# A decoder layer on eight cores: the last early weight loads move from SyncE's DMA queue to GpSimd's, ahead of the expert gathers

## The chip, the cores and the metric

The kernel runs on the 8 cores of one Trainium2 chip, one program on each core with its own inputs. There is no communication between cores. The metric is the device time of the slowest core in microseconds (us), as the median of the runs of the kernel. A profile is one execution, taken on every core; its page and, unless a core is named, its rows are those of the slowest core, which is core 7.

## The reference, cut to what matters

One layer of a decoder, for 256 tokens of width 1024, in float32:

```
proj = x @ w_in            # q, k, v, low-rank q and kv, rotary key, two gates
y_A  = block-sparse causal attention; y_B = latent attention
mix  = (sigmoid(g_A) * (y_A @ W_A) + sigmoid(g_B) * (y_B @ W_B)) @ W_out
h    = LN1(alpha * x + mix)
q      = h @ peer_w_q                       # 8 heads x 2 halves x 128
s_half = q . sub_keys                       # 128 keys a half
experts, gates = top 16 of the sums of the two top-16 lists, per head
a = u_tab[experts] . h ;  w = gates * gelu(a) ;  ffn = w @ v_tab[experts]
r    = alpha * h + ffn
out  = LN2(r + sigmoid(r @ W_g + b_g) * (p @ W_p))
```

The tables `u_tab` and `v_tab` have 16384 rows of 1024 floats each. Each token takes 128 rows of each: 8 heads with 16 experts.

## The kernel before

Each core owns 32 tokens, computes keys and values for all 256, and everything else for its own 32. The weights are read whole by each core, so a core moves 78.72 MB through its 16 DMA engines. Own-token work is laid out with the 32 tokens in four groups of 32 partitions, each for a quarter of the columns (`quartered`, one column group of PE each).

There is no scheduler and no pool: the program is written out by hand, one block for each engine, with semaphores between them, and SBUF addresses are fixed (`memory`). So an engine's order is the order of its lines, and a tensor may be loaded once whatever lay at its address before is done with. `PIECES` says in how many DMAs a weight is loaded; each piece has its own semaphore (`loaded[name][i]`), which a DMA raises by 16 when all 16 DMA engines have delivered their share.

There are two DMA queues. SyncE (SP) issues all weights with the helper `load` (L300): this is q1 in the profile, "hardware_dynamic". GpSimd (POOL) issues the gathers of the expert rows (`gather`, L333), 32 of them, each 128 rows of 8 KB (u and v side by side), and behind them the rest of the last weights (L350, L352): this is q0, "software_dynamic".

SP's end of the program, in order: `w_out1`, then `pwq0` once PE has done the second gate (`gate_full` 2), then `pwq1` once PE has done both branch products (`branch_full` 2; `pwq1` lies where `w_br` lay), then two eighths of `w_ple_gate` once PE has done the mix (`mix_full`; it lies where `w_out1` lay), then the output.

`pwq0` and `pwq1` are the two halves of `peer_w_q`, each 4 MB in four pieces of 1 MB (the profile's 1024.0 KB). PE multiplies `h` by `pwq0`, takes the similarities, DVE finds the first experts (`experts_ready` 1 for eight of them, 2 for sixteen), PE does the same with `pwq1` (`pq_full` 2), and DVE names the last sixteen (`experts_ready` 3). POOL issues gathers 0 to 3 after `experts_ready` 1, gathers 4 to 7 after `pq_full` 2 as well (their slots lie where `w_k`, `w_br` and `pwq1` lay), and from gather 8 on each one waits until PE is done with the slot's last contents (`values_done`). There are 8 slots. For each gather DVE takes the dot product with `h` (L923), ACT the gelu, DVE puts the gate on a diagonal (L913), PE multiplies by the v half (L560).

In the profile's names numbers are left out, so `pwq` is `pwq0` and `pwq1`; in a program's order `pwq_56` is `pwq0`, `pwq_52` is `pwq1`, and `uv_64` to `uv_71` are the 8 slots.

Of the kernel before, what the change touches and what calls it, by code (L numbers as in the profile page):

```python
# [49 lines left out]
PLE_EARLY = 2  # L50
# [52 lines left out]
def memory(nc):  # L103
# [29 lines left out]
    for s in range(SLOTS):  # L133
# [90 lines left out]
PIECES = {"head": 2, "rows4": 1, "w_k": 2, "w_q": 1, "w_v": 2, "w_cq": 1, "w_kv_up": 1, "w_q_up": 1,  # L224
          "w_gate0": 1, "w_gate1": 1, "w_br": 2, "w_out0": 2, "w_out1": 2, "subk": 1, "pwq0": 4, "pwq1": 4, "w_ple_gate": KD,
          "w_ple_proj": HALVES * KP}
# [30 lines left out]
def program(nc, io):  # L257
    m = memory(nc)
# [14 lines left out]
    with ExitStack() as ctx:  # L273
        ps = [ctx.enter_context(nc.psum_tensor(f"bank{b}", [P, 512], F32)) for b in range(8)]
        s = {n: ctx.enter_context(nc.semaphore(n)) for n in SIGNALS}
        loaded = {n: [ctx.enter_context(nc.semaphore(f"{n}_piece{i}_in")) for i in range(count)] for n, count in PIECES.items()}
# [16 lines left out]

        @block.sync
        def _(sp):
            def load(name, pieces=None):
                steps = m[name].shape[1] // PIECES[name]
                for i in range(PIECES[name]) if pieces is None else pieces:
                    k = slice(i * steps, (i + 1) * steps)
                    sp.dma_start(m[name][:, k], io[name][:, k]).then_inc(loaded[name][i], 16)  # L300


            for i in range(PIECES["head"]):
                part = slice(HEAD_PARTS[i], HEAD_PARTS[i + 1])
                sp.dma_start(m["head"][:, part], io["head"][:, part]).then_inc(loaded["head"][i], 16)
            for name in ("rows4", "w_k", "w_q", "w_cq", "w_v", "w_kv_up", "w_q_up", "w_gate0"):
                load(name)

            sp.wait_ge(s["cq_full"], 1)
            load("w_gate1")  # L310
            load("w_out0")
            sp.wait_ge(s["v_full"], 1)
            load("w_br")
            sp.wait_ge(s["qup_full"], 1)
            sp.wait_ge(s["vm_full"], NT)
            load("subk")
            sp.wait_ge(s["gate_full"], 1)
            load("w_out1")
            sp.wait_ge(s["gate_full"], 2)
            load("pwq0")  # L320
            sp.wait_ge(s["branch_full"], 2)
            load("pwq1")
            sp.wait_ge(s["mix_full"], 1)
            load("w_ple_gate", range(PLE_EARLY))

            sp.wait_ge(s["out_ready"], 1)
            sp.dma_start(io["out"], m["y_out"][:]).then_inc(s["out_written"], 16)
            sp.wait_ge(s["out_written"], 16)

        @block.gpsimd  # L330
        def _(pool):
            def gather(dst, table, index, arrived):
                pool.indirect_dma_start(out=dst, out_offset=None, in_=table, in_offset=bass.IndirectOffsetOnAxis(ap=index, axis=0)  # L333
                                        ).then_inc(arrived, 16)


            nc.gpsimd.iota(m["steps"][:], pattern=[[-1, P]], base=0, channel_multiplier=1)
            nc.gpsimd.iota(m["count"][:], pattern=[[1, TK]], base=0, channel_multiplier=0).then_inc(s["steps_made"], 1)

            for g in range(GATHERS):  # L340
                if g in EXPERTS_FROM:
                    pool.wait_ge(s["experts_ready"], EXPERTS_FROM.index(g) + 1)
                if g >= SLOTS:
                    pool.wait_ge(s["values_done"], g - SLOTS + 1)
                else:
                    pool.wait_ge(s["pq_full"], g // (SLOTS // 2) + 1)
                gather(m[f"uv{g % SLOTS}"][:], io["uv"], m["expert"][:, g:g + 1], uv_in[g % SLOTS])

            for k in range(PLE_EARLY, KD):
                pool.dma_start(m["w_ple_gate"][:, k], io["w_ple_gate"][:, k]).then_inc(loaded["w_ple_gate"][k], 16)  # L350
            for k in range(HALVES * KP):
                pool.dma_start(m["w_ple_proj"][:, k], io["w_ple_proj"][:, k]).then_inc(loaded["w_ple_proj"][k], 16)  # L352

# [238 lines left out]
        def _(act):  # L592
# [81 lines left out]
            for e, (pq, turned, _) in enumerate(ROUTE_BANKS):  # L674
                two = slice(2 * e, 2 * e + 2)
                act.wait_ge(s["pq_full"], e + 1)
                copy(m["pq"][:, two, :].rearrange("p i d -> p (i d)"), ps[pq][:, 0:2 * DKH]).then_inc(s["pq_ready"], 1)
                act.wait_ge(s["pqT_full"], e + 1)
                copy(m["pqT"][:, two, :].rearrange("p i d -> p (i d)"), ps[turned][:, 0:2 * P]).then_inc(s["pqT_ready"], 1)
                act.wait_ge(s["hrep_full"], 2 * e + 2)  # L680
                copy(m["h_rep"][:, e * 512:(e + 1) * 512], ps[(2, 7)[e]][:, :]).then_inc(s["hrep_ready"], 1)
# [26 lines left out]
        def _(dve):  # L708
# [109 lines left out]
            def top8(pairs):  # L818

                for src, _, vals, _ in pairs:  # L820
                    dv.done(nc.vector.max(vals[:, 0:8], src))  # L821
                dv.wait(dve)
                for src, _, vals, idx in pairs:
                    dv.done(nc.vector.max_index(idx[:, 0:8], vals[:, 0:8], src))
# [229 lines left out]
```

## Time and profile before

| | |
|---|---|
| median of 3 runs | 245.53 us (245.16 to 245.73) |
| the profiled execution | 245.16 us |
| its longest core, core 7 | 243.1 us from first to last instruction (page: 243.0) |
| its other cores | 240.9 to 243.0 us |
| busy on the slowest core | PE 60%, DVE 37%, ACT 17%, POOL 19% |
| DMA | 78.72 MB in 10133 packets, mean 324 GB/s over the span |

The page cuts the span into 40 slices of some 6 us. Its row "DMA" has the mean busy share of the 16 DMA engines in tenths, its row "GB/s" what they moved. "To landing" is the time from a DMA's issue to its semaphore, so the start of an issue plus this time is when the last of the 16 shares is in. In the chain of work that ended last, a DMA's piece runs from its issue to its landing.

### The profile page before, as it was taken

The numbers are of one execution on the slowest core, as the hardware profiler recorded it, in microseconds if no ns is written. First come the engines' busy times: TensorE is split into PE (matmuls) and PEld (weight loads), VectorE is DVE, ScalarE is ACT, GpSimd is POOL, SyncE is SP. The second block draws the span as 40 slices with busy tenths as digits, with TensorE's granted clock in tenths as the row PEclk, the third lists the DMA queues.
The fourth block names the chain that finished last, engine by engine and source line by source line (L and its number), as shares of the span: only waits on it lengthen the run. The fifth ranks groups of instructions, "written<-read, shape, count | busy, mean of one in ns | idle before, by whom it ended". The sixth has DMA issues, their size and how long they took to land.

```text
span 243.0 us, 3050 instructions; the slowest of 8 cores (240.9 to 243.1 us)
## 1 busy us (share of the span) xinstructions
PE 144.6 (60%) x1253; PEld 67.2 (28%) x1253; DVE 89.2 (37%) x266; ACT 41.4 (17%) x111; POOL 47.1 (19%) x48
## 2 busy tenths in 40 slices
PE   0699999999999527787461073433333333332493
PEld 0473447544747313343120010100000000000152
DVE  3001205000023201112929894565555555545304
ACT  2006003301227503102021310000000000000304
POOL 0000000000000000000543046355535557600000
PEclk9999799999999975879755555555555555555569
DMA  6999999999999999999999999999999999999970
GB/s 180 274 333 337 334 341 353 363 351 340 321 326 352 338 341 345 340 338 356 317 331 312 341 355 328 340 343 341 351 344 349 338 343 341 340 291 319 358 285 26
DMA packets 10133, 78.72 MB, mean 324 GB/s; under 512 B 1156, under 2 KB 1284, under 8 KB 2564
## 3 DMA queue, kind: packets, MB, share of 16 engines
q1 hardware_dynamic: 4328, 40.78, 49.7%
q0 software_dynamic: 5792, 37.75, 45.7%
q8 instruction: 10, 0.16, 0.2%
q14 instruction: 3, 0.02, 0.0%
HBM read 78.39 MB, written 0.13 MB: 323 GB/s over the span
## 4 chain that ended last, share of the span: by engine, by line
DMA 62%; PE 27%; issue 4%; POOL 2%; DVE 2%; ACT 1%; SPq 1%; POOLq 0%; DVEq 0%
DMA uv<-uv_dram,expert 35%; DMA w_br<-w_br_dram 13%; PE bank L362 12%; DMA pwq<-pwq_dram 12%; PE bank L372 6%; PE bank L388 4%; DMA head<-head_dram 3%; POOL uv L333 2%; PE bank L560 2%; PE bank L394 1%; PE bank L378 1%; SPq L300 1%; DVE w_diag L913 1%; ACT L697 1%; ACT act_gelu L690 0%
## 5 line engine op out<-in xcount | busy, mean ns | idle before, releaser
L560 PE MATMUL bank<-uv,w_diag 128*32 128x256 f32 x256 | 34.4, 634 | 66.0 <-DVE w_diag L913 66.0
L333 POOL DMA_INDIRECT uv<-uv_dram,expert x32 | 41.2, 1288 | 162.5 <-DVE expert L864 116.5
L923 DVE SCALAR_TENSOR_TENSOR uv<-uv,h_rep 128x1024 f32<-128x1024 f32 x32 | 39.2, 1227 | 31.4 <-DMA uv<-uv_dram,expert 31.3
L560 PEld LDWEIGHTS bank<-uv,w_diag 128*32 128x32 f32 x256 | 6.6, 141 | 93.8 <-DVE w_diag L913 93.5
L690 ACT ACTIVATE act_gelu<-act 128x1 f32<-128x1 f32 x32 | 6.5, 204 | 82.4 <-DVE uv L923 82.4
L913 DVE TENSOR_SCALAR w_diag<-made,act_gelu,gates 128x32 f32<-128x32 f32 x32 | 13.3, 417 | 6.6 <-ACT act_gelu L690 6.5
L362 PE MATMUL bank<-w_k,head 128*128 128x512 f32 x32 | 15.7, 655 | 0.0
L388 PE MATMUL bank<-head 128*128 128x288 f32 x32 | 10.4, 497 | 8.3 <-DMA head<-head_dram 8.3
L372 PE MATMUL bank<-pwq,hT 128*32 128x256 f32 x128 | 11.6, 509 | 5.5 <-DMA pwq<-pwq_dram 5.5
L362 PE MATMUL bank<-w_v,head 128*128 128x512 f32 x32 | 13.9, 592 | 0.0
L388 PEld LDWEIGHTS bank<-head 128*128 128x128 f32 x32 | 7.5, 239 | 10.7 <-DMA head<-head_dram 8.3
L372 PE MATMUL bank<-w_br,yT 128*32 128x256 f32 x64 | 5.6, 507 | 6.5 <-DMA w_br<-w_br_dram 6.5
L362 PEld LDWEIGHTS bank<-w_k,head 128*128 128x128 f32 x32 | 6.6, 208 | 9.0 <-issue 9.0
L362 PEld LDWEIGHTS bank<-w_v,head 128*128 128x128 f32 x32 | 6.0, 190 | 7.2 <-issue 7.2
L372 PEld LDWEIGHTS bank<-pwq,hT 128*32 128x32 f32 x128 | 4.6, 137 | 11.9 <-DMA pwq<-pwq_dram 8.0
L745 DVE TENSOR_SCALAR mask<-bank,head 128x256 f32<-128x256 f32 x1 | 0.5, 484 | 20.0 <-ACT rows L594 20.0
L372 PE MATMUL bank<-w_gate,head 128*32 128x256 f32 x128 | 7.6, 380 | 0.3 <-DMA w_gate<-w_gate_dram 0.3
L767 DVE RECIPROCAL small<-small 128x1 f32<-128x1 f32 x1 | 0.2, 164 | 20.4 <-ACT small L643 20.4
L821 DVE MAX8 topv<-bank 128x8 f32<-128x128 f32 x4 | 1.0, 290 | 14.3 <-PE bank L547 14.3
L372 PE MATMUL bank<-w_ple_gate,rT 128*32 128x256 f32 x64 | 5.8, 537 | 0.4 <-ACT rT L594 0.4
L372 PEld LDWEIGHTS bank<-w_gate,head 128*32 128x32 f32 x128 | 4.8, 110 | 2.9 <-issue 1.3
L248 DVE TENSOR_TENSOR rope_tmp<-k,head 128x64 f32<-128x64 f32 x4 | 0.7, 222 | 12.9 <-ACT k L594 12.9
(217 smaller groups left out, 160.6 us busy)
## 6 DMA issues: line engine op xcount, KB each, us to landing
w_gate<-w_gate_dram SPq DMA_DIRECT2D x2, 4096.0 KB, 38.7
pwq<-pwq_dram SPq DMA_DIRECT2D x8, 1024.0 KB, 25.5
w_out<-w_out_dram SPq DMA_DIRECT2D x4, 1024.0 KB, 28.3
w_br<-w_br_dram SPq DMA_DIRECT2D x2, 2048.0 KB, 28.2
w_ple_gate<-w_ple_gate_dram POOLq DMA_DIRECT2D x6, 512.0 KB, 24.8
w_k<-w_k_dram SPq DMA_DIRECT2D x2, 1024.0 KB, 14.6
w_q<-w_q_dram SPq DMA_DIRECT2D x1, 2048.0 KB, 21.4
w_cq<-w_cq_dram SPq DMA_DIRECT2D x1, 2048.0 KB, 26.9
```

The costliest lines, as they stand in the source:

```text
L300: sp.dma_start(m[name][:, k], io[name][:, k]).then_inc(loaded[name][i], 16)
L333: pool.indirect_dma_start(out=dst, out_offset=None, in_=table, in_offset=bass.IndirectOffsetOnAxis(ap=index, axis=0)).then_inc(arrived, 16)
L362: last = nc.tensor.matmul(ps[bank + n][:, 0:cols], m["xT"][:, k, n * P:(n + 1) * P], m[name][:, k, :], start=(k == 0), stop=(k == KD - 1))
L372: last = nc.tensor.matmul(tile(bank, c, at, at + cols), stationary(k), m[name][:, begin + k, c * cols:(c + 1) * cols], start=(first and k ...
L378: return nc.tensor.transpose(ps[bank][0:width, at:at + P], x, ident)
L388: last = nc.tensor.matmul(ps[n][:, 0:CKR], m["xT"][:, k, n * P:(n + 1) * P], m["w_ckv"][:, k, :], start=(k == 0), stop=(k == KD - 1))
L394: nc.tensor.matmul(ps[4 + i][:, :], m["rows4"][:, R_SEL:R_SEL + P], m["rows4"][:, i * 512:(i + 1) * 512], start=True, stop=True).then_inc( ...
L560: last = nc.tensor.matmul(tile(7, c, 0, DQ), m["w_diag"][:, g % WE, :], m[f"uv{g % SLOTS}"][:, D + c * DQ:D + (c + 1) * DQ], start=(g == 0 ...
L690: nc.scalar.activation(m["act_gelu"][:, g:g + 1], m["act"][:, g:g + 1], ACT.Gelu).then_inc(s["gelu_ready"], 1)
L697: nc.scalar.activation(warm[:, 0:1], ident[:, 0:1], ACT.Sqrt)
L913: nc.vector.tensor_scalar(m["w_diag"][:, g % WE, :], tok, m["act_gelu"][:, g:g + 1], m["gates"][:, g:g + 1], ALU.mult, ALU.mult).then_inc( ...
L923: nc.vector.scalar_tensor_tensor(out=u, in0=u, scalar=1.0, in1=m["h_rep"][:], op0=ALU.mult, op1=ALU.mult, accum_out=m["act"][:, g:g + 1]). ...
```

## The change

SP no longer loads `pwq1` and the first two eighths of `w_ple_gate`; the argument `pieces` of `load` goes. GpSimd issues them instead, on its own queue, ahead of the gathers. It waits for both branch products, as SP did, and besides for piece 2 of `pwq0` (of pieces 0 to 3), issues the four pieces of `pwq1`, waits for the mix, issues two pieces of `w_ple_gate`, and goes on to the gathers. The pieces, their sizes, addresses and semaphores stay as they were.

```diff
-            for i in range(PIECES[name]) if pieces is None else pieces:
+            for i in range(PIECES[name]):
...
             sp.wait_ge(s["gate_full"], 2)
             load("pwq0")
-            sp.wait_ge(s["branch_full"], 2)
-            load("pwq1")
-            sp.wait_ge(s["mix_full"], 1)
-            load("w_ple_gate", range(PLE_EARLY))
...
+            def part(name, i):
+                steps = m[name].shape[1] // PIECES[name]
+                k = slice(i * steps, (i + 1) * steps)
+                pool.dma_start(m[name][:, k], io[name][:, k]).then_inc(loaded[name][i], 16)
+
+            pool.wait_ge(s["branch_full"], 2)
+            pool.wait_ge(loaded["pwq0"][PIECES["pwq0"] - 2], 16)
+            for i in range(PIECES["pwq1"]):
+                part("pwq1", i)
+            pool.wait_ge(s["mix_full"], 1)
+            for k in range(PLE_EARLY):
+                part("w_ple_gate", k)
...
             for k in range(PLE_EARLY, KD):
-                pool.dma_start(m["w_ple_gate"][:, k], io["w_ple_gate"][:, k]).then_inc(loaded["w_ple_gate"][k], 16)
+                part("w_ple_gate", k)
```

On GpSimd, from its start to its first gathers, before:

```order
L337 IOTA steps 128x128
L338 IOTA count 128x16
L333 DMA uv_64<-uv_dram,expert 128x2048
L333 DMA uv_65<-uv_dram,expert 128x2048
L333 DMA uv_66<-uv_dram,expert 128x2048
L333 DMA uv_67<-uv_dram,expert 128x2048
```

And the same place of the changed program:

```order
L333 IOTA steps 128x128
L334 IOTA count 128x16
L339 DMA pwq_52<-pwq_dram 128x2048 x4
L339 DMA w_ple_gate<-w_ple_gate_dram 128x1024 x2
L329 DMA uv_64<-uv_dram,expert 128x2048
L329 DMA uv_65<-uv_dram,expert 128x2048
```

Six direct DMAs now stand on this engine between the two iotas and the first gather.

On SyncE, the end of its order, as a difference (- before, + after):

```order
 L300 DMA w_out_62<-w_out_dram 128x2048 x2
 L300 DMA pwq_56<-pwq_dram 128x2048 x4
-L300 DMA pwq_52<-pwq_dram 128x2048 x4
-L300 DMA w_ple_gate<-w_ple_gate_dram 128x1024 x2
-L327 DMA out_dram<-y_out 128x256
+L323 DMA out_dram<-y_out 128x256
```

Those six have left SyncE, whose last load is now `pwq0`. The order of PE, DVE and ACT is the same apart from line numbers.

## Rows read from the trace of the kernel before

**Rows 1.** The page: 40 slices, the DMA queues, the chain's shares.

```profile
DMA  6999999999999999999999999999999999999970
GB/s 180 274 333 337 334 341 353 363 351 340 321 326 352 338 341 345 340 338 356 317 331 312 341 355 328 340 343 341 351 344 349 338 343 341 340 291 319 358 285 26
q1 hardware_dynamic: 4328, 40.78, 49.7%
q0 software_dynamic: 5792, 37.75, 45.7%
```

**Rows 2.** Chain of work that ended last: start us, us, what.

```profile
57.36 31.98 DMA w_br<-w_br_dram
...
94.38 28.05 DMA pwq<-pwq_dram
...
128.69 22.58 DMA uv<-uv_dram,expert
...
175.88 21.31 DMA uv<-uv_dram,expert
```

**Rows 3.** Stretches of core 7; at the end PEclk, DMA share, GB/s.

```profile
90.00:120.00 30.00, 22.80 (x230) 10.96 (x226) 8.25 (x39) 4.38 (x10) 1.81 (x2) 0.72 1.00 342
130.00:140.00 10.00, 0.00 (x0) 0.00 (x0) 8.76 (x29) 2.18 (x6) 0.00 (x0) 0.50 0.99 326
140.00:150.00 10.00, 5.52 (x44) 1.12 (x48) 7.57 (x18) 1.22 (x6) 6.36 (x5) 0.50 1.01 329
150.00:200.00 50.00, 18.73 (x144) 3.71 (x144) 28.13 (x50) 3.25 (x16) 24.44 (x18) 0.50 0.99 343
```

**Rows 4.** Tile pwq, core 7: pwq0's piece 2, then piece 3 (issue; issue to landing).

```profile
L300 SPq DMA_DIRECT2D pwq<-pwq_dram x1: 1326/1326/1326, 78.5 to 78.5; - x1
DMA to landing us min/median/max: 28.6/28.6/28.6
...
L300 SPq DMA_DIRECT2D pwq<-pwq_dram x1: 535/535/535, 79.9 to 79.9; - x1
DMA to landing us min/median/max: 30.5/30.5/30.5
```

**Rows 5.** Timeline of POOL, core 7: start us, us, instruction, idle before.

```profile
117.92 1.14 POOL L333 DMA_INDIRECT uv<-uv_dram,expert  x1 [116.76 <-DVE expert L864]
...
142.56 1.35 POOL L333 DMA_INDIRECT uv<-uv_dram,expert  x1 [12.93 <-PE bank L560]
...
205.08 3.23 POOL L350 DMA_DIRECT2D w_ple_gate<-w_ple_gate_dram  x6
```

**Rows 6.** Core 0: timeline of POOL, then DMA of 121.5:122.2 and 122.2:122.6.

```profile
119.89 1.14 POOL L333 DMA_INDIRECT uv<-uv_dram,expert  x1 [118.72 <-DVE expert L864]
...
q1 hardware_dynamic: 57, 0.22, 84.8%
...
q0 software_dynamic: 1, 0.01, 20.1%
```

**Rows 7.** Core 7, DMA of 121:122 (one queue), then of 122:123.

```profile
q1 hardware_dynamic: 82, 0.35, 95.0%
...
q0 software_dynamic: 9, 0.07, 28.4%
```

**Rows 8.** Timelines of PE and DVE, core 7.

```profile
94.83 6.32 PE L372 MATMUL bank<-w_out,mergedT 128*32 128x256 f32 x64 [0.47 <-ACT mergedT L594]
...
114.01 0.50 DVE L821 MAX8 topv<-bank 128x8 f32<-128x128 f32 x2 [9.52 <-PE bank L547]
...
144.96 1.23 DVE L923 SCALAR_TENSOR_TENSOR uv<-uv,h_rep 128x1024 f32<-128x1024 f32 x1 [0.29 <-DMA uv<-uv_dram,expert]
```

**Rows 9.** Stretches around the first gathers: core 0 (two), core 7 (one).

```profile
118.00:132.00 14.00, 6.32 (x90) 2.76 (x78) 11.94 (x56) 2.54 (x4) 7.73 (x8) 0.72 0.97 314
132.00:146.00 14.00, 4.32 (x32) 0.81 (x32) 11.31 (x28) 2.99 (x10) 3.78 (x4) 0.50 0.99 339
...
118.00:132.00 14.00, 5.63 (x58) 2.29 (x58) 9.02 (x42) 2.54 (x4) 7.64 (x8) 0.60 0.99 335
```

More of the change, by code:

```diff
@@ L295, in _, with load @@
         def _(sp):
-            def load(name, pieces=None):
+            def load(name):
                 steps = m[name].shape[1] // PIECES[name]
-                for i in range(PIECES[name]) if pieces is None else pieces:
+                for i in range(PIECES[name]):
                     k = slice(i * steps, (i + 1) * steps)
```

## The prediction

> **What bounds the kernel now.** I began with the row of DMA shares in the page [rows 1]. It stands at 9 from the second slice to the slice before the last but one, with 310 to 360 GB/s in nearly every slice: the 16 DMA engines are the bound of this kernel from its first microseconds to about 7 us before its end. The bytes are split nearly evenly over the two queues, 40.78 and 37.75 MB. What shortens the kernel must then move fewer bytes, move them at a higher rate, or fill a hole in the stream, and there is no hole to be seen.
>
> The chain of waits says the same in other words [rows 2]: it hangs on landings. The last of w_br lands at 57.36 + 31.98 = 89.34 us, the last piece of pwq1 at 94.38 + 28.05 = 122.43, gather 7 at 128.69 + 22.58 = 151.27, gather 22 at 175.88 + 21.31 = 197.19. Between the first two lie 11 transfers of 1 MB (subk, two of w_out1, four of pwq0, four of pwq1), so SyncE's queue gives 33.09 / 11 = 3.01 us a piece. Between the last two lie 15 gathers of the same size, so GpSimd's queue gives 45.92 / 15 = 3.06 us. In between, from 122.43 to 151.27, lie eight gathers and the two eighths of w_ple_gate, 9 MB in 28.84 us, which is 3.20 us each. The stretches by core 7 give 342 GB/s for q1 alone (90 to 120), 343 for q0 alone (150 to 200), and 326 and 329 from 130 to 150 [rows 3].
>
> Compute has slack here. The first dot product that waits for a gather starts at 144.96 with 0.29 us of idle time before it [rows 8]; gather 8 is issued at 142.56 [rows 5], while the gathers before it keep the engines busy until 151.27 [rows 2]. The issue of gather 8 could come 8.7 us later before the queue ran dry. A delay of PE or DVE of a microsecond or two in the routing, in either kernel, is hidden under that; beyond 8.7 us it would be paid in full.
>
> **The change, part by part.**
>
> What is removed costs nothing and gives nothing: six issues on SyncE, which then waits for the output anyway.
>
> What is moved: 4 MB of pwq1 and 1 MB of w_ple_gate, the same pieces, from q1 to q0. The place in the stream is almost the same. Before, pwq1 came right behind pwq0; now it does too. The two eighths of w_ple_gate came next, sharing the engines with the first gathers, and are wanted only after gather 31. So no landing that anybody waits for changes by the order. The price is that of 5 pieces of 1 MB on the other queue: nothing by 342 against 343 GB/s [rows 3], and 5 x (3.06 - 3.01) = 0.25 us by the landings [rows 2]. I take 0.1, nearer to the stretches, because they average over more packets and all 16 engines.
>
> POOL's own time: the trace has no direct DMA of 1 MB on POOL. Six of 512 KB with as many rows (128) take 3.23 us in all, 0.54 each [rows 5]; a gather of 1 MB takes 1.14 [rows 5]. So six issues cost between 3.2 and 6 x 1.14 = 6.8 us. They begin when piece 2 of pwq0 is in, at 78.5 + 28.6 = 107.1 us [rows 4], and end at 110.3 to 113.9. Behind them on POOL stands gather 0, which waits for the first experts until 117.92 [rows 5], so the cover is 4 to 7.6 us. Without it, each microsecond of lateness would still first eat into the backlog of the queue. The wait for the mix is over before POOL comes to it: PE's w_out ends at 94.83 + 6.32 = 101.15 [rows 8].
>
> The wait that is added: POOL issues pwq1 when pwq0's third piece has fully landed, 107.1. What is left for q1 then is its last piece, and it lands at 79.9 + 30.5 = 110.4 us [rows 4]. Before, pwq1 was issued from 92 to 94 us and stood ready behind it. Now the slowest of the 16 engines has 3.3 us of work left at the moment of the issue, and the fastest, which runs ahead of it, has less. How long is it until the first packet of q0? Core 0 shows it nearly bare: gather 0 is issued at 119.89, no packet of q0 starts from 121.5 to 122.2, one does between 122.2 and 122.6 [rows 6], so 2.3 to 2.7 us, 1.14 of it the instruction itself. On core 7 the gather is issued at 117.92 and the first packets of q0 come only after 122 [rows 5, 7], 4.1 to 5.1 us; there q1 still had a piece of pwq1 and w_ple_gate in front. In the changed kernel q1 has nothing left behind pwq0, so I take core 0's value, less the difference of the instruction (1.14 to 0.54): 1.7 to 2.7 us after 107.1, so 108.8 to 109.8. The slowest engine goes on without a hole, since 110.4 is later. The fastest ones idle for a microsecond or two. The kernel ends with the last of the 16 shares, so this costs nothing if the engines are independent, and the mean idle time of all, which I estimate at 0.5 us from the 3.3 us between two pieces, if they share one limit. I take 0.1.
>
> The Trainium skill (DMA: Bandwidth & Descriptors, section Specifications) puts the first byte at some 1 us for GpSimd's path and 0.6 us for SyncE's. By it the first packet of pwq1 would be there at 108.1, and the hole would be smaller still; no row of this trace confirms so short a time, since core 0's is 2.3 us at least.
>
> Sum: 245.16 (the profiled execution: a span of 243.1 on core 7 and 2.1 around it) + 0.1 + 0.1 = 245.36. That execution is the fastest of the three shown; against the median the same 0.2 gives 245.53 + 0.2 = **245.7 us**. Both ends of the unknown costs: 0 + 0 and 0.25 + 0.5, so 245.5 to 246.3 for this case.
>
> **The rivals.**
>
> *The hand-over leaves a hole (slower).* If the first packet of q0 comes as late after the issue as on core 7, 4.1 to 5.1 us [rows 5, 7], then it starts at 111.2 to 112.2, and even the slowest engine stands still for 0.8 to 1.8 us after 110.4. Nothing gives that back in a kernel bound by DMA: 245.5 + 1.3 = 246.8. It decides from 3.3 us between issue and first packet. Against it: core 0's 2.3 us, and that q1 is empty behind pwq0.
>
> *Two queues at once cost something, and now they are apart (faster).* While both queues have work, from 118 to 132 us, core 0 moves 314 GB/s, against 339 in the 14 us behind it [rows 9]. If the mixing did that, the changed kernel, in which gathers stand behind w_ple_gate in one queue, wins 14 x (1 - 314/339) = 1.0 us: 244.5. Against it: core 7, the slowest, has 335 in the same stretch [rows 9], with both queues at work, and falls to 326 and 329 when q0 is alone, from 130 to 150 [rows 3]. So the dip is there on core 7, but at another time, and I don't think that mixing is its cause.
>
> *GpSimd's queue is slower by more than I take (slower, but little).* A transfer counts when the slowest of 16 shares is in; if a few engines were worse on this queue, its landings would spread. With the 3.20 us a piece of the eight gathers and w_ple_gate instead of 3.01, five pieces cost 0.95 us [rows 2]; with the 3.06 of later ones 0.25. The middle of it is 0.6: 246.1. The Trainium skill (DMA: Bandwidth & Descriptors, section Latency and other measured facts) speaks for this rival: it says that engines 7 and 15 are usually slower, and suspects the descriptor rings of GpSimd's path. By that rule the trace should show q0 slower over long stretches, and its 343 against 342 GB/s [rows 3] does not.
>
> **How the numbers follow.** A difference of 0.2%, 0.5 us, is about what a measurement of this kernel can tell from none; that is 245.04 to 246.02. Chances: my forecast 0.50, of which 0.42 within 0.2%, 0.03 faster and 0.05 slower; the mixing 0.22, all faster; the hole 0.18, all slower; the slower queue 0.10, 0.08 of it slower and 0.02 within. Together faster 0.25, same 0.44, slower 0.31. The range goes from 244.4, just past the faster rival's price of 244.5, so that a third of that rival stays out (0.08), to 246.9, just past the hole at its middle price of 246.8 (about 0.09 stays out).
>
> **What the profile of the changed kernel would show.** POOL has six DMA issues from about 107.1 on, done before 114, and gather 0 still at about 118. The first packets of q0 come at 108.8 to 109.8, and the DMA share of 107 to 112 stays at 0.97 or more on core 7; were it near 0.8, the hole is there. pwq1's last piece lands at 122.4 to 122.8, q1 is silent from 110.4 to the output, w_ple_gate's two eighths are in by about 126, and gather 7 lands at 151.3 to 151.8. If gather 7 lands at 150.5 or earlier on every core, the mixing was costly. If gather 7 is on time but the end is not, the rate of the queue afterwards differs, and my step on the price of the queue was wrong. What would make the prediction wrong: a start of q0 later than 3.3 us after its issue, or a rate in 110 to 150 that differs by over 1.2% (0.5 in 40 us) from before.

## The result, and the profile after

The change makes the kernel slower. Ten runs of it have a median of 247.88 us (247.4 to 248.36), ten of the kernel before on the same chip 245.68 (245.16 to 246.58): a ratio of 1.0088, with a 95% interval of 1.0073 to 1.0102, or 2.2 us. The prediction gave 245.7, a range of 244.4 to 246.9, and "within 0.2%" as the likeliest. The way it went was one of its rivals, the hole at the hand-over, to which it had given 0.18.

The profiled execution of the changed kernel took 248.06 us; its longest core is core 2 with 246.2, and the other cores have 242.0 to 245.7. The page of core 2, its slices of DMA share and rate, and its two queues, answer to [rows 1] (the page in [rows 1] is that of core 3, whose span is 243.0 us, and not of core 7):

```profile
span 246.2 us, 3051 instructions; the slowest of 8 cores (242.0 to 246.2 us)
DMA  6999999999999999959999999999999999999960
GB/s 174 277 339 341 326 343 356 353 346 357 326 327 351 330 346 350 345 202 301 304 341 343 350 341 342 349 338 339 354 347 342 343 284 325 347 337 340 339 270 24
q0 software_dynamic: 6656, 42.99, 51.5%
q1 hardware_dynamic: 3464, 35.54, 42.7%
```

Where the row of shares had nothing but nines, there is a 5 in the 18th slice (104.6 to 110.8 us), with 202 GB/s, and behind it two slices at 301 and 304. That 5 is what this study is about. The queues show that the change did what it says: 5.24 MB have gone from q1 to q0.

The chain of waits on core 2, with start, us and what, answers to [rows 2]:

```profile
79.17 27.50 DMA pwq<-pwq_dram
106.67 0.02 issue
106.69 0.02 POOLq L342
106.71 0.61 issue
107.33 1.73 POOL pwq L339 x3
109.06 15.97 DMA pwq<-pwq_dram
...
131.04 22.18 DMA uv<-uv_dram,expert
...
178.24 21.02 DMA uv<-uv_dram,expert
```

pwq1's last piece lands at 125.03, 2.6 us later than the 122.43 of before, gather 7 at 153.22 in place of 151.27, gather 22 at 199.26 in place of 197.19. So about 2 us are lost by 125 us, and nothing behind gives them back; core 2's span is 3.1 us longer than core 7's before. The chain now runs through the new wait: landing of pwq0's piece 2, GpSimd, the landing of pwq1.

GpSimd's timeline on core 2 (start, us, instruction, idle before) answers to [rows 5]:

```profile
107.33 2.28 POOL L339 DMA_DIRECT2D pwq<-pwq_dram  x4 [106.16 <-DMA pwq<-pwq_dram]
109.58 1.07 POOL L339 DMA_DIRECT2D w_ple_gate<-w_ple_gate_dram  x2
119.00 1.00 POOL L329 DMA_INDIRECT uv<-uv_dram,expert  x1 [8.34 <-DVE expert L873]
```

The six issues take 3.35 us, 0.57 us for a 1 MB piece and 0.54 for a 512 KB one, and GpSimd is free 8.3 us before gather 0 may go. What comes late is the data. On core 2, pwq0's piece 3 (80.4 us, 29.6 to landing), pwq1's piece 0, and the packets of four short stretches, 107.5 to 108, 108.4 to 108.8, 109.4 to 110.2 and 110.2 to 110.6 (a packet is counted whole in the stretch in which it starts):

```profile
L300 SPq DMA_DIRECT2D pwq<-pwq_dram x1: 637/637/637, 80.4 to 80.4; - x1
DMA to landing us min/median/max: 29.6/29.6/29.6
...
L339 POOL DMA_DIRECT2D pwq<-pwq_dram x1: 691/691/691, 107.3 to 107.3; - x1
DMA to landing us min/median/max: 7.4/7.4/7.4
...
q1 hardware_dynamic: 19, 0.10, 47.1%
...
q1 hardware_dynamic: 2, 0.01, 5.0%
...
q1 hardware_dynamic: 1, 0.00, 0.1%
...
q0 software_dynamic: 12, 0.10, 95.6%
```

About 1 us after the landing at 106.7, half of the engines have nothing left of q1. From 109.4 to 110.2 one packet starts, and it carries no data: the last data of q1 were under way before 109.4, although the semaphore is complete only at 110.0. The first packets of q0 start after 110.2: at least 3.5 us after the landing at 106.7 and 2.9 us after the start of the issue.

Core 2 is the latest of the eight. Core 3 is the earliest: its GpSimd issue, q1 from 106.9 to 107.7, where q0 starts nothing, and q0 from 107.7 to 107.9:

```profile
106.39 2.27 POOL L339 DMA_DIRECT2D pwq<-pwq_dram  x4 [105.22 <-DMA pwq<-pwq_dram]
...
q1 hardware_dynamic: 17, 0.07, 22.3%
...
q0 software_dynamic: 9, 0.07, 253.4%
```

Read in the same way on every core (us; the idle time is the mean over the 16 engines from 104 to 120 us):

| core | piece 2 lands | issue starts | first packet of q0 | from issue to packet | idle | span |
|---|---|---|---|---|---|---|
| 0 | 106.7 | 107.4 | 109.0 | 1.6 | 2.1 | 245.5 |
| 1 | 106.6 | 107.2 | 108.6 | 1.4 | 1.6 | 243.8 |
| 2 | 106.7 | 107.3 | 110.2 | 2.9 | 2.6 | 246.2 |
| 3 | 105.7 | 106.4 | 107.8 | 1.4 | 1.0 | 242.0 |
| 4 | 106.7 | 107.3 | 108.9 | 1.6 | 1.4 | 245.7 |
| 5 | 106.6 | 107.2 | 108.6 | 1.4 | 1.6 | 243.7 |
| 6 | 106.3 | 106.9 | 108.3 | 1.4 | 1.3 | 242.8 |
| 7 | 106.7 | 107.4 | 110.0 | 2.6 | 2.2 | 244.5 |

Six cores have q0's first packet 1.4 to 1.6 us after the issue, cores 2 and 7 a microsecond or more later. And every core has the hole, also those six. For cores 0 to 7 in this order, the stretch from 104 to 120 us (the last two columns are DMA share and GB/s):

```profile
104.00:120.00 16.00, 11.18 (x121) 5.07 (x120) 6.59 (x35) 1.44 (x4) 5.91 (x9) 0.84 0.87 272
104.00:120.00 16.00, 12.29 (x132) 6.05 (x136) 6.01 (x33) 1.75 (x4) 5.29 (x9) 0.81 0.90 294
104.00:120.00 16.00, 11.08 (x109) 4.88 (x100) 4.52 (x26) 1.37 (x3) 4.32 (x7) 0.74 0.84 265
104.00:120.00 16.00, 9.83 (x124) 4.37 (x116) 7.69 (x39) 1.36 (x3) 6.91 (x10) 0.93 0.94 319
104.00:120.00 16.00, 11.43 (x112) 5.07 (x104) 4.14 (x24) 1.36 (x3) 3.89 (x7) 0.72 0.91 284
104.00:120.00 16.00, 9.94 (x116) 4.36 (x108) 7.14 (x38) 1.36 (x3) 6.33 (x10) 0.82 0.90 293
104.00:120.00 16.00, 9.91 (x123) 4.56 (x116) 7.36 (x39) 1.36 (x3) 6.49 (x10) 0.82 0.92 306
104.00:120.00 16.00, 9.56 (x120) 4.26 (x112) 6.88 (x35) 1.36 (x3) 6.24 (x9) 0.93 0.86 271
```

The mean share is 0.89, where the kernel before has 0.98 to 1.00 on every core. An engine stands still for 16 x 0.11 = 1.7 us on average; on core 2, the slowest, for 2.6 us, on core 3, the fastest at 242.0, for 1.0. The stretches of core 2 in the changed kernel, and last of the kernel before from 112 to 124:

```profile
104.00:108.00 4.00, 3.02 (x37) 1.01 (x28) 0.00 (x0) 0.00 (x0) 0.67 (x1) 0.80 0.91 317
108.00:112.00 4.00, 1.93 (x16) 0.59 (x16) 0.00 (x0) 0.00 (x0) 2.65 (x6) 0.63 0.47 164
112.00:124.00 12.00, 7.44 (x72) 3.70 (x72) 8.21 (x41) 1.37 (x3) 3.84 (x4) 0.78 0.99 297
```

```profile
112.00:124.00 12.00, 8.20 (x87) 4.00 (x86) 8.75 (x42) 0.98 (x2) 4.74 (x5) 0.78 0.99 340
```

The hole itself is the share of 0.47. Behind it there is a second thing to see: from 112 to 124 all engines are at work again, but move 297 GB/s. This too is so on every core: 285 to 315, 298 on average, against 329 to 346 and 339 before. From 124 to 136 it is the other way round, 342 on average against the 322 of the kernel before, so about half of that loss comes back.

### The profile page after: what moved, and what is told of

Same layout as the page of the kernel before. It is cut to its first block, busy times and chain, and to the rows that moved or that the text cites. A ratio compares the mean times of both kernels' runs of the same rounds, so it can differ in the third digit from the quotient of the medians.

```text
span 246.2 us, 3051 instructions; the slowest of 8 cores (242.0 to 246.2 us)
## 1 busy us (share of the span) xinstructions
PE 145.3 (59%) x1253; PEld 67.3 (27%) x1253; DVE 88.5 (36%) x266; ACT 41.2 (17%) x111; POOL 49.1 (20%) x54
## 4 chain that ended last, share of the span: by engine, by line
DMA 55%; PE 34%; issue 4%; POOL 2%; DVE 2%; ACT 1%; SPq 0%; POOLq 0%; DVEq 0%
DMA uv<-uv_dram,expert 34%; DMA pwq<-pwq_dram 18%; PE bank L371 12%; PE bank L381 9%; PE bank L397 4%; DMA head<-head_dram 3%; PE bank L569 2%; POOL uv L329 2%; PE bank L403 1%; PE bank L451 1%; PE bank L459 1%; PE bank L387 1%; POOL pwq L339 1%; DVE w_diag L922 1%; ACT L706 1%
## 5 line engine op out<-in xcount | busy, mean ns | idle before, releaser
L329 POOL DMA_INDIRECT uv<-uv_dram,expert x32 | 39.9, 1247 | 56.5 <-PE bank L569 41.2
L339 POOL DMA_DIRECT2D pwq<-pwq_dram x4 | 2.3, 589 | 106.2 <-DMA pwq<-pwq_dram 106.2
L381 PE MATMUL bank<-w_ple_gate,rT 128*32 128x256 f32 x64 | 6.3, 577 | 0.4 <-ACT rT L603 0.4
```

The source lines that it names most:

```text
L339: pool.dma_start(m[name][:, k], io[name][:, k]).then_inc(loaded[name][i], 16)
L381: last = nc.tensor.matmul(tile(bank, c, at, at + cols), stationary(k), m[name][:, begin + k, c * cols:(c + 1) * cols], start=(first and k ...
```

## The experiments

Theory one: the added wait leaves the DMA engines without work while q0 starts, and the idle time is the price. Theory two: the moved bytes are slower on GpSimd's queue. All ratios are to the kernel before, run beside each on the same chip. The chips differ: the kernel before took 245.8 us beside the repeat, the bridge and the half step, and 249.5 to 249.6 beside the other runs, so only ratios are compared.

| | ratio (95% interval) | mean DMA share, 104 to 120 us | idle, us |
|---|---|---|---|
| changed kernel | 1.0088 (1.0073 to 1.0102) | 0.89 | 1.7 |
| the same again | 1.0116 (1.0095 to 1.0137) | 0.88 | 1.9 |
| bridge: one piece of pwq1 left on SyncE | 0.9991 (0.9978 to 1.0004) | 1.00 | 0.0 |
| wait for piece 1 | 0.9990 (0.9971 to 1.0009) | 0.99 | 0.1 |
| piece 1 and a delay | 0.9998 (0.9984 to 1.0012) | 0.98 | 0.2 |
| wait for piece 3 | 1.0219 (1.0187 to 1.0251) | 0.70 | 4.9 |
| before, with the wait on SyncE | 1.0082 (1.0057 to 1.0107) | 0.93 | 1.1 |
| before, only w_ple_gate moved | 1.0016 (0.9999 to 1.0033) | | |
| no added wait | 1.0492 (1.0459 to 1.0526) | 0.99 | hole at 124 to 140 |
| before, four tiny DMAs first | 1.0073 (1.0045 to 1.0100) | | holes on two cores |
| before, eight tiny DMAs | 1.0107 (1.0070 to 1.0144) | | holes on two cores |

### The changed kernel once more

No edit.

> The changed kernel as it is, timed once more beside the two below on the same chip. Expected: a ratio of 1.007 to 1.010 to the kernel before, and from 104 to 120 us some 1.7 us of idle time as the mean over the DMA engines.

It is 1.0116 this time, a little more than expected, with 1.9 us of idle time on average and 3.2 on core 7, its slowest. The size of the loss may vary between chips; its sign doesn't. The late start of q0 is seen again, on other cores: cores 0, 2, 5 and 7 have q0's first packet 2.5 to 2.8 us after the issue and spans of 245.4 to 246.7 us, cores 1, 3, 4 and 6 have it 1.4 us after and spans of 242.8 to 244.2.

### A bridge: the same wait, one piece more on SyncE's queue

```diff
             load("pwq0")
+            sp.wait_ge(s["branch_full"], 2)
+            sp.dma_start(m["pwq1"][:, 0:2], io["pwq1"][:, 0:2]).then_inc(loaded["pwq1"][0], 16)
...
-            for i in range(PIECES["pwq1"]):
+            for i in range(1, PIECES["pwq1"]):
                 part("pwq1", i)
```

> The changed kernel, but the first of pwq1's four pieces stays on SyncE's queue, issued at branch_full as before. GpSimd issues the other three at the same moment as in the changed kernel, with the same wait, on the same queue. So q1 has one piece more (3.1 us) to bridge the start of q0. Theory of the hole: no idle time, ratio 0.999 to 1.001. Rival, that there is a cost of GpSimd's queue or of the wait besides the hole: 1.003 or more, by three quarters of the loss if it goes by the bytes.

0.9991, no difference to the kernel before. GpSimd and DMA on core 2:

```profile
108.15 1.75 POOL L341 DMA_DIRECT2D pwq<-pwq_dram  x3 [106.99 <-DMA pwq<-pwq_dram]
...
108.00:112.00 4.00, 2.28 (x31) 0.74 (x20) 0.00 (x0) 0.00 (x0) 2.78 (x5) 0.66 1.00 338
112.00:124.00 12.00, 9.20 (x92) 4.56 (x88) 7.76 (x40) 1.36 (x3) 3.61 (x4) 0.68 1.00 336
```

GpSimd waits for the same landing, issues on this core no earlier than in the changed kernel, and sends 4 of the 5 MB through q0. But q1 holds one more piece, the share from 108 to 112 is 1.00 where it was 0.47, and from 112 to 124 there are 336 GB/s where there were 297. So neither the queue nor the wait as such costs anything; that q1 runs empty does. This one run decides between the two theories, and it speaks for it that the low rate behind the hole comes with the hole and not with the bytes.

### The wait moved by one piece, either way

```diff
-            pool.wait_ge(loaded["pwq0"][PIECES["pwq0"] - 2], 16)
+            pool.wait_ge(loaded["pwq0"][1], 16)
```

> The changed kernel, but GpSimd waits for piece 1 of pwq0 in place of piece 2, so it issues pwq1 one piece (3.1 us) earlier, while q1 still has two pieces to move. Theory of the hole (in the changed kernel the DMA engines stand still for 1.7 us on average between 104 and 116 us, because q0 starts 2 to 3 us after its issue and most engines are done with q1 by then): the hole closes, idle time from 104 to 116 falls from 1.7 to under 0.3 us, first packet of q0 at about 106, and the time falls from 247.9 to about 246.2, with the rest of the loss left to something else. Rival, that the bytes themselves are slower on GpSimd's queue: the time stays at 247.5 to 248.

The idle time goes as expected, and with it the whole loss: 0.9990, not the 1.002 that I had expected to be left to something else. The first packets of q0 came at 108.2 to 110.2, not at 106, as the landings are 2 to 3 us later on this chip.

```diff
-            pool.wait_ge(loaded["pwq0"][PIECES["pwq0"] - 2], 16)
+            pool.wait_ge(loaded["pwq0"][3], 16)
```

> The changed kernel, but GpSimd waits for the last piece of pwq0, so pwq1 is issued one piece later, when q1 is empty. Theory of the hole: every microsecond of lateness is paid in full, 3.1 us more: 251.0, DMA share near 0.5 from 108 to 116. Rival, that only a fixed start-up of GpSimd's queue is paid or that slack in the gathers gives the hole back: under 249.

1.0219, which is 5.5 us, where the changed kernel lost 2.2: 3.3 us more for an issue that is one piece later. On core 0 the stretch from 112 to 116 is empty:

```profile
108.00:112.00 4.00, 3.27 (x36) 1.17 (x28) 0.00 (x0) 0.00 (x0) 0.00 (x0) 0.68 0.64 242
112.00:116.00 4.00, 2.54 (x37) 1.29 (x37) 0.00 (x0) 1.36 (x3) 2.48 (x5) 1.00 0.00 0
116.00:120.00 4.00, 1.10 (x8) 0.65 (x4) 3.58 (x22) 0.00 (x0) 0.86 (x2) 1.00 0.90 268
```

With q1 empty the two starts of q0 stand alone: on cores 0, 2, 5 and 7 its first packet comes 2.6 to 2.8 us after the issue (113.53 and 116.3 on core 0), on cores 1, 3, 4 and 6 1.4 us after (112.24 and 113.6 on core 3). The four late cores have spans of 252.1 to 253.0 us, the four others 249.5 to 250.5. Why a core is late is not known.

Nothing behind absorbs it: the price of a late issue is its lateness, from the point where the queue in front runs empty.

### Half a step

```diff
+    o = put("delay", [P, 12, TK], o, I32)
...
-            pool.wait_ge(loaded["pwq0"][PIECES["pwq0"] - 2], 16)
+            pool.wait_ge(loaded["pwq0"][1], 16)
+            for i in range(12):
+                nc.gpsimd.iota(m["delay"][:, i], pattern=[[1, TK]], base=0, channel_multiplier=0)
```

> The changed kernel, waiting for piece 1 of pwq0 and then running twelve short iotas (1 to 2 us) on GpSimd, so that the issue falls between that of the run with piece 1 and that of the changed kernel. If the slowest engine alone counted, it would be free of a hole and the ratio 1.000. If the mean idle time counts: the faster engines stand for a short while, 0.2 to 0.8 us of mean idle time, ratio 1.001 to 1.004.

The issue falls at 105.5 on core 2, where the changed kernel has 107.3, and 108 to 112 has a share of 0.94. The mean idle time is 0.2 us, and the ratio 0.9998. This doesn't part mean from slowest, since 0.2 us can't be measured here; it shows that an issue 1.8 us earlier is enough. No run gives the price of a mean idle time between 0.2 and 1 us: a kernel that was to issue when half of piece 2's shares were in gave no time.

### The wait alone, on SyncE's queue

```diff
             sp.wait_ge(s["branch_full"], 2)
+            sp.wait_ge(loaded["pwq0"][2], 16)
             load("pwq1")
```

> The kernel before, with one wait more: SyncE waits for piece 2 of pwq0 before it issues pwq1 on its own queue. It parts the wait from the queue. Theory of the hole: the wait alone opens one, but a smaller one if SyncE's queue starts sooner after its issue than GpSimd's 2 to 3 us: 0.3 to 1.0 us of idle time, 246.0 to 246.7. If the wait is the whole cost, whatever the queue: 247.4. If it is all the queue's: 245.7, as before.

1.0082, as much as the changed kernel within the intervals. So the hole does not need GpSimd. On core 5, its slowest, the chain shows piece 2 landing at 109.31 and SyncE's issue at 109.38, and from 108 to 112 the share is 0.61:

```profile
79.11 30.20 DMA pwq<-pwq_dram
...
109.38 0.33 SPq L300
...
108.00:112.00 4.00, 2.27 (x28) 0.65 (x20) 0.00 (x0) 0.00 (x0) 0.00 (x0) 0.76 0.61 217
112.00:116.00 4.00, 3.17 (x20) 1.42 (x20) 0.00 (x0) 0.77 (x2) 0.00 (x0) 0.51 0.92 293
```

SyncE wakes up in 0.07 us where GpSimd takes 0.66, and the mean idle time is 1.1 us where it was 1.7; but the loss is as large. I had expected 0.3 to 1.0 us of both: the idle time is just above that, and the loss, 2.0 us, is twice the upper end. The low rate behind the hole is here too, 296 GB/s from 112 to 124 as the mean of the cores, and GpSimd's queue has no part in it.

### Only w_ple_gate moved

```diff
-            sp.wait_ge(s["mix_full"], 1)
-            load("w_ple_gate", range(PLE_EARLY))
...
+            pool.wait_ge(s["mix_full"], 1)
+            pool.wait_ge(loaded["pwq1"][1], 16)
+            for k in range(PLE_EARLY):
+                pool.dma_start(m["w_ple_gate"][:, k], io["w_ple_gate"][:, k]).then_inc(loaded["w_ple_gate"][k], 16)
```

> The kernel before, with pwq1 left on SyncE and only the two eighths of w_ple_gate moved to GpSimd ahead of the gathers, issued when piece 1 of pwq1 has landed (about 116.4), while q1 has two more pieces to move, so no hole can open. If gathers beside w_ple_gate in two queues cost something, as one rival of the prediction had it: 244.7. If order and queue of these bytes are nothing: 245.7. A second look is at positions: in both kernels the 1st to 4th and the 29th to 32nd transfer of GpSimd's queue take 3.3 to 3.5 us in place of 3.06; if it is the position and not what is moved, then here the half-size w_ple_gate pieces take positions 1 and 2, gathers 0 and 1 take 3 and 4, and gathers 26 to 29 are the slow ones of the second time.

1.0016, with an interval that just holds 1: nothing, or 0.4 us worse. The faster rival of the prediction, that gathers beside w_ple_gate in two queues cost 1 us, is gone. The second look, at positions, is followed up below with tiny DMAs.

### No added wait

```diff
-            pool.wait_ge(loaded["pwq0"][PIECES["pwq0"] - 2], 16)
```

> The changed kernel without the added wait: GpSimd issues pwq1 when the branch products are done, at about 93 us, beside pwq0 in the other queue. Theory: the two halves share the engines, pwq0's last piece lands up to 8 us later than the 110.4 of before, the first experts come at about 125, when GpSimd's queue has run dry, and a hole of 2 to 4 us opens ahead of gather 0: ratio 1.008 to 1.016. Rival, that sharing hardly delays pwq0, because most of it is through by then: ratio within 0.2% of 1.

1.0492, 12.3 us: far outside both. On core 0, GpSimd issues pwq1 at 92.97, and PE's matmuls on pwq0 show what that does to pwq0:

```profile
108.52 1.94 PE L380 MATMUL bank<-pwq,hT 128*32 128x256 f32 x16
113.95 1.94 PE L380 MATMUL bank<-pwq,hT 128*32 128x256 f32 x16 [3.50 <-DMA pwq<-pwq_dram]
120.62 1.93 PE L380 MATMUL bank<-pwq,hT 128*32 128x256 f32 x16 [4.73 <-DMA pwq<-pwq_dram]
126.16 1.94 PE L380 MATMUL bank<-pwq,hT 128*32 128x256 f32 x16 [3.61 <-DMA pwq<-pwq_dram]
...
134.71 0.99 POOL L329 DMA_INDIRECT uv<-uv_dram,expert  x1 [30.08 <-DVE expert L872]
...
124.00:136.00 12.00, 9.33 (x104) 4.83 (x104) 4.81 (x28) 1.36 (x3) 0.99 (x1) 0.66 0.17 64
136.00:140.00 4.00, 1.37 (x26) 0.75 (x22) 3.69 (x14) 1.33 (x4) 3.08 (x4) 0.81 0.60 213
```

The pieces of pwq0 come 5.4 to 6.7 us apart, not 3: the two queues share the engines evenly (from 108 to 124 us q0 moves 2.73 MB and q1 2.59), and the last piece is there at 126, not at 110. All that can be loaded is nearly in by then (from 124 to 136 the share is 0.17), the first experts are not known, and gather 0 goes at 134.71. The hole is now in front of the gathers and has 12 x 0.83 + 4 x 0.40 = 11.6 us. So the added wait protects pwq0. The expectation had the mechanism, and a sixth to a third of the size: I let pwq0 be 8 us late, and it was 16, the last of all that was queued.

### Tiny DMAs ahead

```diff
+    o = put("filler", [P, 8, 16], o)
...
+            def filler(begin, end):
+                for i in range(begin, end):
+                    pool.dma_start(m["filler"][:, i], io["w_kv_up"][:, 0, 0:16]).then_inc(fill_in[i], 16)
...
+            filler(0, 4)
```

> The kernel before, with four tiny DMAs (128 rows of 64 bytes, read by nobody) issued by GpSimd at its very start. They move every gather four positions back in GpSimd's queue. Theory of the positions (on the first chip the 1st to 4th and the 29th to 32nd transfer of this queue took 3.3 to 3.5 us in place of 3.06): gathers 0 to 3 become as fast as the others, and gathers 24 to 27 are the slow ones; ratio 0.997 to 0.999. Rival, that the slow stretches belong to the time or the rows gathered: gathers 28 to 31 stay slow, ratio 1.000.

With four more ahead of gather 24:

> As the run with four tiny DMAs at the start, and four more ahead of gather 24, so that both groups of slow positions (1 to 4 and 29 to 32) are taken by DMAs of 8 KB. Theory of the positions: no slow gathers at all, ratio 0.994 to 0.997. Rival: 1.000, or slower by GpSimd's time for four more issues (some 2 us, hidden under the queue's backlog).

Both are slower, 1.0073 and 1.0107, so the theory of positions falls in this form. The rates say the same. The page of the first of the two (core 1, slices of 6.2 us) has its low slices of 315 and 317 GB/s at 224 to 236 us, on the last four gathers, as the kernel before has its 291 and 319 at 213 to 225 us [rows 1], on the other chip; the four gathers ahead of them, which should have become the slow ones, run at 338 and more. That the place goes by the bytes sent, which 8 KB hardly change, is not excluded: the changed kernel has its low slice, 284 GB/s, earlier, at 197 to 203 us, with 5 MB sent ahead of the gathers. What the run loses is again a hole. Cores 1 and 5 are its slowest, with 248.5 and 248.4 us against 243.5 to 246.9 on the others, while the mean of the cores is hardly longer (246.6 against 246.4). The page's slices, then GpSimd and a stretch of core 1:

```profile
GB/s 209 239 323 323 343 323 356 318 337 353 324 316 349 330 318 355 327 342 343 322 245 326 324 324 334 332 335 343 342 330 345 338 343 343 339 338 315 317 288 26
...
125.00 1.00 POOL L335 DMA_INDIRECT uv<-uv_dram,expert  x1 [121.28 <-DVE expert L871]
...
124.00:128.00 4.00, 1.07 (x16) 0.42 (x16) 3.73 (x18) 0.00 (x0) 2.45 (x3) 0.95 0.66 185
```

Gather 0 is issued at 125.00, and at 125.52 on core 5, where the six other cores have 118.8 to 121.4, and q1 is nearly through by then: the gathers' cover is w_ple_gate, which ends soon after. Why four DMAs of 8 KB at the start make the first experts 4 to 6 us late on these two cores is not settled by these runs.

## Why the prediction was wrong

**What bounds the kernel.** Right, and more strictly than I used it: with DMA the bound throughout, what the engines stand still is added to the result. I applied that to the rival only.

**GpSimd's own time.** Right in its conclusion: 3.35 us against 3.2 to 6.8, done 8.3 us before gather 0. A 1 MB piece costs nearly the same as a 512 KB one.

**The price of the queue, 0.1 us.** Right, as far as it can be measured: the bridge sends 4 MB through q0 at a ratio of 0.9991, the wait for piece 1 sends all five at 0.9990.

**The work left at the hand-over, and the idle time of the mean engine: this step failed.** I gave q1 3.3 us of work at the moment of the issue, from one landing to the next, and estimated the mean idle time at 0.5 us at the most, of which I took 0.1. But the landing of piece 3 is that of the last share. On core 2, half of the engines had nothing left of q1 some 1 us after the landing of piece 2, and the last data were under way before 109.4, where the semaphore was complete at 110.0. The measured idle time is 1.7 us a mean engine; the other rows of the table say the same, and core 7, whose DMA share I expected to stay at 0.97 or more, has 0.53 from 108 to 112 us. What counts is the time from each engine's own end to the first packet of q0, and that is long when the issue hangs on the last share of the piece before. The mean of the cores' spans rises by nearly as much, from 242.4 to 244.3, so idle time of the engines that finish early is not free.

**The start of q0: right on six cores, by two errors that cancel, and missed on two.** I put the first packet 1.7 to 2.7 us after the landing of pwq0's piece 2. On six cores it came 2.0 to 2.3 us after it, on cores 7 and 2 3.3 and 3.6. The first error is that a landing is not yet the issue: between 106.67 and 107.33 the chain shows 0.66 us in which GpSimd wakes up. The second is core 0's 2.3 to 2.7 us from issue to packet [rows 6], too long for the 1.4 to 1.6 us of six cores; I subtracted 0.6 for the shorter instruction, which no row supported, and came out right. For cores 2 and 7, with 2.9 and 2.6 us, the same subtraction was wrong. This start alone did not decide: the six cores that had it as predicted still idled for 1.0 to 2.1 us.

The Trainium skill's figure (DMA: Bandwidth & Descriptors, section Specifications) of about 1 us to the first byte on GpSimd's path is shorter than what this trace shows: 1.4 to 2.9 us from the start of the issue. Its 0.6 us for SyncE's path is not seen in the run with the wait on SyncE either. There core 7 issues at 108.73 and the share is 0.42 from 109.8 to 110.2 and 1.01 only behind that; core 5 issues at 109.38 and the share is 0.22 from 110.6 to 111.2.

**The rival of the hole (0.18).** It had the outcome, and not its condition or its price. It wanted q0 to start over 3.3 us after the issue, and no core was later than 2.9; counted from the landing, which the prediction set equal to the issue, only core 2 was past it. The hole came on all eight. Its price was 1.3 us, and the loss is 2.2.

The sum with the measured terms is 245.7 + 1.6, and 0.6 are missing of the 2.2. In the other two kernels with a hole that keep the order, the loss is over the added idle time too: 2.0 against 1.0 (the wait on SyncE) and 5.5 against 4.8 (piece 3). The spans of all cores in all runs say where most of it is. The mean of the cores rises by 2.1 us in the repeat (242.7 to 244.8), by 1.6 with the wait on SyncE and by 5.1 with piece 3; the slowest core rises by 3.0, 2.1 and 5.7. So 0.6 to 0.9 us are there because the cores lie further apart, the late ones at the end, and the time is that of the slowest. The mean itself rises by 0.3 to 0.6 us more than the idle time. The low rate behind the hole can account for that, as it costs 12 x (1 - 298/339) = 1.5 us by itself and about half comes back by 136 us; that it does is not shown.

**The backlog of 8.7 us.** Right, but no help. Backlog hides late issues behind it; here the late issue was itself the head of the stream.

**The rival of mixed queues (0.22).** Wrong: no gain where w_ple_gate left q1, and none where the hole was closed.

## What to carry to other kernels

In a kernel that DMA bounds, don't let the next transfer's issue hang on the landing of the one before last: a landing is the end of the slowest share, and then come the waking of the engine, the issue, and the start of the queue, 2.0 to 3.6 us here, while the fast shares of the last transfer are done after 1 us or so. Keep a further megabyte (3 us) queued, and the same change costs nothing. And a second queue is no place to put work "behind" the first: it shares the engines evenly at once, and what is urgent in the first then takes twice as long.

## What the runs showed of the hardware

- From a landing to the issue that waits for it: 0.66 us on GpSimd, 0.07 us on SyncE. From the start of GpSimd's issue to the first packet of its queue, with the engines free or nearly so: 1.4 to 1.6 us on some cores, 2.5 to 2.9 on others (cores 2 and 7 in the changed kernel; 0, 2, 5 and 7 in its repeat and with the wait for piece 3). The late cores are among the four longest in each of the three profiles. The cause is open.
- The semaphore of a DMA can be complete later than its data are moved: on core 2, pwq0's last data packets started before 109.4, and the landing is at 110.0.
- A direct DMA on GpSimd takes 0.54 to 0.57 us for 128 rows, whether they have 4 or 8 KB.
- Two queues with 1 MB pieces each share the 16 engines evenly: a piece takes 5.4 to 6.7 us in place of 3.
- After a hole the engines moved 298 GB/s for some 12 us at a share of 0.99, as the mean of the cores, and 296 with the wait on SyncE, where the kernel before moved 339 and the bridge 336. The two kernels that wait for piece 1, with hardly a hole, lie between, at 324 and 327. These are three chips, and the kernel before was profiled on one of them. What makes it is not known.
